# A hybrid diffusion step on eight cores: the first norm's root moved from the inputs of the recurrent products to their results

**Profile.** One profiled execution on the slowest core, in us unless ns is written; L12 is line 12 of the kernel. 1 busy time (PEld: TensorE's weight loads), 2 busy tenths in 40 slices (PEclk: granted clock), 3 DMA queues, 4 the chain that ended last, 5 costly groups with the idle time before them and its releaser, 6 DMA issues.

```text
span 617.7 us, 11655 instructions; the slowest of 8 cores (606.7 to 617.7 us)
## 1 busy us (share of the span) xinstructions
PE 570.4 (92%) x4950; PEld 448.3 (73%) x4950; DVE 404.9 (66%) x598; ACT 319.2 (52%) x508; POOL 14.5 (2%) x32
## 2 busy tenths in 40 slices
PE   5779999999999977989798999969988999998997
PEld 5369789897879856944576777847765887888675
DVE  4878555568758878483874736455767767674864
ACT  4734313842750854832664654345645757654653
POOL 1150000000000000000000000000000000000000
PEclk9859999999999996989999999979999999999999
DMA  8999895594999999994969599799669077746951
GB/s 222 305 331 326 270 282 190 191 305 153 304 353 302 301 318 320 332 297 161 278 228 277 182 321 336 235 312 343 218 194 344 8 274 273 265 145 233 311 208 42
DMA packets 49075, 158.90 MB, mean 257 GB/s; under 512 B 1764, under 2 KB 11364, under 8 KB 42304
## 3 DMA queue, kind: packets, MB, share of 16 engines
q1 hardware_dynamic: 48320, 155.85, 77.7%
q0 software_dynamic: 560, 2.08, 1.0%
q10 hardware_dynamic: 144, 0.24, 0.1%
HBM read 157.50 MB, written 0.66 MB: 256 GB/s over the span
## 4 chain that ended last, share of the span: by engine, by line
PE 40%; DMA 6%; DVE 3%; issue 1%; ACT 1%; DVEq 0%
PE bank L593 9%; PE bank L595 8%; PE bank L594 8%; PE bank L761 5%; DMA ring<-in_l_ffn_w_out 4%; PE bank L664 3%; DMA ring<-in_l_ffn_w_in 2%; DVE w_lo L1479 1%; PE bank L561 1%; PE bank L741 1%; PE bank L588 1%; PE bank L825 1%; PE bank L582 1%; ACT w_hi L1037 1%; PE bank L808 0%
## 5 line engine op out<-in xcount | busy, mean ns | idle before, releaser
L1479 DVE TENSOR_TENSOR w_lo<-ring,w_hi 128x1024 fp32r<-128x1024 f32 (+1 forms) x140 | 157.9, 1161 | 82.9 <-ACT w_hi L1037 82.3
L1037 ACT ACTIVATE w_hi<-ring 128x1024 fp32r<-128x1024 f32 (+1 forms) x140 | 137.0, 1007 | 85.0 <-PE bank L595 32.1
L593 PE MATMUL bank<-w_hi,hT_hi 128*128 128x512 f32 (+1 forms) x192 | 74.5, 388 | 4.0 <-DVE hT_lo L1485 3.3
L595 PE MATMUL bank<-w_lo,hT_hi 128*128 128x512 f32 (+1 forms) x192 | 72.8, 379 | 0.0
L594 PE MATMUL bank<-w_hi,hT_lo 128*128 128x512 f32 (+1 forms) x192 | 72.8, 379 | 0.0
L652 PEld LDWEIGHTS bank<-u,ring 128*128 128x128 f32 x512 | 67.6, 195 | 6.9 <-DMA ring<-in_gate_w 4.8
L652 PE MATMUL bank<-u,ring 128*128 128x146 f32 (+1 forms) x512 | 68.4, 296 | 3.1 <-DMA ring<-in_gate_w 3.1
L593 PE MATMUL bank<-h_hi,ring_split 128*128 128x350 f32 x168 | 59.1, 352 | 0.9 <-DVE h_lo L1351 0.9
L594 PE MATMUL bank<-h_hi,ring_split 128*128 128x350 f32 x168 | 54.2, 323 | 0.0
L595 PE MATMUL bank<-h_lo,ring_split 128*128 128x350 f32 x168 | 54.2, 323 | 0.0
L999 ACT ACTIVATE lru<-bank,vec 128x146 f32<-128x146 f32 (+1 forms) x128 | 38.1, 412 | 20.9 <-PE bank L652 14.2
(11 more groups left out here) (170 smaller groups left out, 795.9 us busy)
## 6 DMA issues: line engine op xcount, KB each, us to landing
ring<-in_l_mod_w SPq DMA_DIRECT2D x20, 2048.0 KB, 15.2
ring<-in_l_ffn_w_in SPq DMA_DIRECT2D x20, 2048.0 KB, 14.5
ring<-in_l_ffn_w_out SPq DMA_DIRECT2D x10, 2048.0 KB, 15.4
ring<-in_gate_w SPq DMA_DIRECT2D x8, 2048.0 KB, 15.9
ring<-in_first_mod_w SPq DMA_DIRECT2D x4, 2048.0 KB, 27.0
h<-in_x_slots SPq DMA_DIRECT2D x8, 525.0 KB, 13.0
ring<-in_l_w_in SPq DMA_DIRECT2D x4, 1024.0 KB, 15.8
ring<-in_l_w_in SPq DMA_DIRECT2D x2, 2048.0 KB, 24.9
```

The lines of the kernel that those rows point to most:

```text
L593: pe.matmul(out, x_hi, hi, start=first, stop=False)
L595: return pe.matmul(out, x_hi, lo, start=False, stop=final)
L1037: act.activation(w_hi[:, i % NSPLIT, 0:n], src, ACT.Copy).then_inc(hi_ready, 1)
L1479: dve.tensor_tensor(w_lo[:, i % NSPLIT, 0:n], src, w_hi[:, i % NSPLIT, 0:n].bitcast(F32), ALU.subtract).then_inc(lo_ready, 1)
```

**Starting point.**

- time, median of 2 runs: 623.22 us (623.07 to 623.37)
- profiled execution: 619.61 us, span 617.7 us on core 1
- spans of the 8 cores: 606.7 to 617.7 us, granted TensorE clock 0.964 to 0.983
- busy over the span: PE 92%, PEld 73%, DVE 66%, ACT 52%, POOL 2%

**Reference program.**

```python
def rms_norm(x, g):
    x32 = x.astype(jnp.float32)
    y = x32 * lax.rsqrt(jnp.mean(x32 * x32, axis=-1, keepdims=True) + EPS)
    return (y * g.astype(jnp.float32)).astype(x.dtype)
...
def rglru_mixer(h, h0, w_in, conv_w, conv_b, wa, ba, wx, bx, lam, w_out):
    z = h @ w_in
    gate_br, rec = jnp.split(z, 2, axis=-1)
    u = centred_depthwise_conv(rec, conv_w, conv_b)
    hf, sf = rglru_direction(u, wa[0], ba[0], wx[0], bx[0], lam[0], h0[:, 0], False)
    hb, sb = rglru_direction(u, wa[1], ba[1], wx[1], bx[1], lam[1], h0[:, 1], True)
    mixed = (hf + hb) * jax.nn.gelu(gate_br.astype(jnp.float32))
    y = mixed.astype(h.dtype) @ w_out
    return y, jnp.stack([sf, sb], axis=1).astype(h.dtype)
...
def layer_forward(x, cond, p, h0):
    sh1, sc1, g1, sh2, sc2, g2 = modulation(cond, p['mod_w'], p['mod_b'])
    h = rms_norm(x, p['mix_pre_g']) * (1.0 + sc1) + sh1
    state = None
    if p['kind'] == 'rglru':
        y, state = rglru_mixer(h, h0, p['w_in'], p['conv_w'], p['conv_b'], p['gate_a_w'], p['gate_a_b'],
                               p['gate_x_w'], p['gate_x_b'], p['lam'], p['w_out'])
    else:
        y = pool_mixer(h, p['pool_w'], p['pool_b'], p['pool_scale'])
    x = x + g1 * rms_norm(y, p['mix_post_g'])
    h = rms_norm(x, p['ffn_pre_g']) * (1.0 + sc2) + sh2
    x = x + g2 * rms_norm(swiglu(h, p['ffn_w_in'], p['ffn_w_out']), p['ffn_post_g'])
    return x, state
```

**Modification.**

- `rec` is now the product of the weights with `h` times the gain, without root and shift. ScalarE copies it, GpSimd multiplies each copied piece (350 columns) by the slots' roots, and VectorE's conv waits for that. The roots are needed only then.
- The shift goes through the same product: column 0 of `h` holds the shift, so `rec[:, 0]` is the shift's product, which is taken as a bias, times the sum of the taps, into the conv's constant. At masked places VectorE adds the bias, multiplies by the mask and takes the bias away again.
- x is loaded between the chunks of modulation weights, two channel tiles at a time; the first chunk and the first recurrent weights come ahead of it. The position products are copied out of PSUM by ScalarE and VectorE in turn, and added to x later by one operation per channel tile.
- The sums of squares, the roots, and their spreading stand among the first products; the last product is that of channel tile 6.
- The window of `h` for the branch product gets root and shift by three more VectorE operations.
- The 16 operations that make the injections are three.

```diff
--- before.py
+++ after.py
@@ -119,7 +121,7 @@
 def items_in_order():
-    mixer = [("rec", 0)] + [("cmod", q) for q in range(CHUNKS)]
+    mixer = [("cmod", 0), ("rec", 0)] + [("cmod", q) for q in range(1, CHUNKS)]
@@ -475,8 +489,6 @@
...
-            for k in range(KT):
-                sp.dma_start(h[:, k, :], a["x_slots"][:, k, :]).then_inc(x_landed[k], 16)
@@ -486,6 +498,9 @@
...
+                if x == ("rec", 0) or x[0] == "cmod" and x[1]:
+                    for t in range(2 * x[1], 2 * x[1] + 2):
+                        sp.dma_start(h[:, t, :], a["x_slots"][:, t, :]).then_inc(x_landed[t], 16)
@@ -529,8 +544,9 @@
...
-                    out, v = claim(pe, ("rstd", j)), slice(32 * j, 32 * (j + 1))
-                    pe.matmul(out[:, 0:t1 - t0], firsts[v, :], token_rstd[v, 0:t1 - t0], start=True, stop=True).then_inc(ready, 1)
+                    out = claim(pe, ("rstd", j))
+                    pe.matmul(out[:, 0:t1 - t0], ident[:, 32 * j:32 * j + 1].to_broadcast([P, P]), token_rstd[:, 0:t1 - t0],
+                              start=True, stop=True).then_inc(ready, 1)
             def chunk_modulation(q):
@@ -601,7 +617,8 @@
                 def product(c, k):
...
-                    first, final, e = k == 0, k == KT - 1, k * LB + j * P
+                    first, e = k == 0, k * LB + j * P
+                    final = k == (KT - 1 if n else KT - 2)
@@ -615,9 +632,10 @@
...
-                        pe.wait_ge(h_ready, k + 1)
...
+                        else:
+                            pe.wait_ge(gained, KT)
@@ -840,29 +858,32 @@
...
-                if k >= 3:
-                    slot_stats(k - 3)
-            for k in range(KT - 3, KT):
-                slot_stats(k)
-            taken(pe, ("pos", 6, 0))
-            warm_up(ones, SHORT_PAUSE, bank[bank_of(("pos", 6, 0))])
-            spread_rstd()
+                if k == 5:
+                    chunk_modulation(0)
+            chunk_columns(0)
+            taken(pe, ("cols", 0))
+            warm_up(ident, PAUSE, bank[bank_of(("cols", 0))])
+            slot_stats(0)
+            slot_stats(1)
             def first_channels(k):
...
-            chunk_modulation(0)
-            chunk_columns(0)
-            warm_up(ident, SHORT_PAUSE, bank[bank_of(("pos", 6, 0))])
+            first_channels(0)
...
+                k = 2 * q
...
-                first_channels(2 * q - 2)
+                slot_stats(k)
...
-                first_channels(2 * q - 1)
+                first_channels(k - 1)
+                slot_stats(k + 1)
+                if q < CHUNKS - 1:
+                    first_channels(k)
+            first_channels(KT - 1)
+            spread_rstd()
...
-            first_channels(KT - 1)
@@ -888,6 +909,17 @@
...
+        def by_act(k, c):
+            return (CT * k + c) % 2 == 1
+        def copy_position(engine, k, c):
+            unit, v = ("pos", k, c), slice(c * CW, (c + 1) * CW)
+            src, out = take(engine, unit)[:, 0:CW], pos_all[:, k, v] if k < KS else rec[:, v]
+            ins = engine.activation(out, src, ACT.Copy) if by_act(k, c) else engine.tensor_copy(out, src)
+            ins.then_inc(freed[bank_of(unit)], 1)
...
         def _(act):
@@ -911,18 +943,28 @@
...
-            act.wait_ge(lam_abs, 1)
-            act.activation(rates[:, 1, :], rates[:, 0, :], ACT.Exp, scale=-1.0).then_inc(lam_exp, 1)
-            act.wait_ge(eps_ready, 1)
-            load_functions(ACT.Sqrt)
...
-                taken(act, ("pos", k, CT - 1))
-                if k >= 4:
-                    act.wait_ge(stat_read, k - 3)
-                act.activation(squares[:, k % 4, :], h[:, k, :], ACT.Square, scale=D ** -0.5).then_inc(squared, 1)
-            act.wait_ge(eps_ready, 1)
-            src = take(act, ("stat",))
-            act.activation(token_rstd[:, :], src[:, 0:TOK], ACT.Sqrt, bias=eps).then_inc(freed[bank_of(("stat",))], 1)
+                if k == 6:
+                    act.wait_ge(lam_abs, 1)
+                    act.activation(rates[:, 1, :], rates[:, 0, :], ACT.Exp, scale=-1.0).then_inc(lam_exp, 1)
+                    act.wait_ge(eps_ready, 1)
+                    load_functions(ACT.Sqrt)
+                for c in range(CT):
+                    if by_act(k, c):
+                        copy_position(act, k, c)
+            def square(k):
+                act.wait_ge(summed, k + 1)
+                if k >= SQUARES:
+                    act.wait_ge(stat_read, k - SQUARES + 1)
+                act.activation(squares[:, k % SQUARES, :], h[:, k, :], ACT.Square, scale=D ** -0.5).then_inc(squared, 1)
+            def round_h(k):
+                act.wait_ge(gained, k + 1)
+                act.activation(h_hi[:, k, :], h[:, k, :], ACT.Copy).then_inc(h_ready, 1)
             def copy_pair(n):
@@ -946,19 +988,19 @@
...
+            for q in range(CHUNKS):
+                square(2 * q)
+                square(2 * q + 1)
+                round_h(2 * q)
+                if 2 * q + 1 < KS:
+                    round_h(2 * q + 1)
+            src = take(act, ("stat",))
+            act.activation(token_rstd[:, :], src[:, 0:TOK], ACT.Sqrt, bias=eps).then_inc(freed[bank_of(("stat",))], 1)
...
-                own = max(t0, j * TOK)
-                act.activation(rstd_cols[:, own:t1], src[:, own - t0:t1 - t0], ACT.Copy).then_inc(freed[bank_of(("rstd", j))], 1)
-            for q in range(CHUNKS):
-                taken(act, ("cols", q))
-                for k in (2 * q, 2 * q + 1):
-                    act.wait_ge(normed, k + 1)
-                    affine = {"scale": cols[:, KT + k:KT + k + 1], "bias": cols[:, k:k + 1]}
-                    act.activation(h_hi[:, k, :] if k < KS else h[:, k, :], h[:, k, :], ACT.Identity, **affine).then_inc(h_ready, 1)
-                    if k < KS and k % 2:
-                        act.wait_ge(h_ready, k + 1)
-                        act.activation(h[:, k, :], h[:, k, :], ACT.Identity, **affine).then_inc(h_whole, 1)
+                own, end = max(t0, j * TOK, FIRST_COL), min(t1, FIRST_COL + USED)
+                ins = act.activation(rstd_cols[:, own - FIRST_COL:end - FIRST_COL], src[:, own - t0:end - t0], ACT.Copy)
+                ins.then_inc(freed[bank_of(("rstd", j))], 1)
...
             def copy_recurrent(n):
@@ -966,9 +1008,6 @@
...
-                    else:
-                        act.wait_ge(normed, KT)
@@ -1194,32 +1233,51 @@
...
+            def injections():
+                dve.wait_ge(const_landed, 16)
+                for side, (out, at) in enumerate(((inject, C_OHF), (inject_right, C_OHB))):
+                    hot = const[:, at:at + 16].rearrange("p (o t) -> p o t", o=1).to_broadcast([P, KT, 16])
+                    state = vec[:, V_STATE + side:V_STATE + 2 * KT:2].rearrange("p (k o) -> p k o", o=1).to_broadcast([P, KT, 16])
+                    ins = dve.tensor_tensor(out[:, :, :], hot, state, ALU.mult)
+                link(ins)
+                link(dve.tensor_tensor(inject[:, :, :], inject[:, :, :], inject_right[:, :, :], ALU.add))
+                taps = vec[:, V_CONVW:V_CONVW + 4 * KT].rearrange("p (k i) -> p k i", i=4)
+                link(dve.tensor_tensor(tap_sum, taps[:, :, 0], taps[:, :, 1], ALU.add))
+                for i in range(2, 4):
+                    link(dve.tensor_tensor(tap_sum, tap_sum, taps[:, :, i], ALU.add))
+            def inverse_of_rates():
+                dve.wait_ge(lam_exp, 1)
+                link(dve.tensor_scalar(rates[:, 3, :], rates[:, 1, :], 2.0, None, ALU.add))
+                dve.reciprocal(rates[:, 3, :], rates[:, 3, :]).then_inc(lam_inverse, 1)
...
+                if k == 6:
+                    injections()
+                for c in range(CT):
+                    if not by_act(k, c):
+                        copy_position(dve, k, c)
+            def add_position(k):
...
-                    unit, v = ("pos", k, c), slice(c * CW, (c + 1) * CW)
-                    src = take(dve, unit)
-                    dve.tensor_tensor(h[:, k, v], h[:, k, v], src[:, 0:CW], ALU.add).then_inc(freed[bank_of(unit)], 1)
-            for j in range(2):
-                link(dve.memset(lru[:, j, :, 0:MARGIN], 0.0))
-            dve.wait_ge(lam_exp, 1)
-            link(dve.tensor_scalar(rates[:, 3, :], rates[:, 1, :], 2.0, None, ALU.add))
-            dve.reciprocal(rates[:, 3, :], rates[:, 3, :]).then_inc(lam_inverse, 1)
-            dve.wait_ge(const_landed, 16)
-            for k in range(KT):
-                ins = dve.tensor_scalar(inject[:, k, :], const[:, C_OHF:C_OHF + 16], vec[:, V_STATE + 2 * k:V_STATE + 2 * k + 1], None, ALU.mult)
-            link(ins)
-            for k in range(KT):
-                ins = dve.scalar_tensor_tensor(out=inject[:, k, :], in0=const[:, C_OHB:C_OHB + 16],
-                                               scalar=vec[:, V_STATE + 2 * k + 1:V_STATE + 2 * k + 2], in1=inject[:, k, :],
-                                               op0=ALU.mult, op1=ALU.add)
-            link(ins)
-            taken(dve, ("stat",))
```

(130 more changed lines are left out.)

**Predicted.** Full DMA queues until about 75 us and TensorE from 45 us were taken as the bound. Lead -3 to -5, +6 to +9 behind, minus 3 to 5 of waits, summed to about +1 us: 624 us, range 614 to 633.

**Effect.** New time over old: 1.0067, so slower.

The ratio of the time after to the time before is 1.0067 (95% interval 1.0039 to 1.0095), so the changed kernel takes about 627.4 us: 4.2 us more. It was forecast at 624 us (614 to 633). The ratio uses undisturbed executions only, and those of the changed kernel took 623.2 to 627.92 us. The profiled execution took 623.2 us, with a span of 621.2 us on core 0. Over all executions that the ratio uses, the mean span of the eight cores was 616.3 us; the kernel before had 613.2 us when it ran beside the first four experiments.

The account below looks back on a forecast made before the run.

Parts of the forecast that it names:

- The chains: Full DMA queues until about 75 us, TensorE busy from 45 us; later VectorE's convs and the scans, which end the mixer.
- The first products end near 66 us, 7 to 9 us earlier: First recurrent tiles: products start with x's first channels, so modulation begins at 66 us instead of 74.86.
- TensorE's next products hang on the load of the second recurrent weights: After the first products: the weights' split waited for a DMA until 71.16 us; TensorE's lead is about 7 us at most.
- The early convs slip against TensorE's lead: Convs before the first gates: they slip 3 to 5 us against TensorE's lead of 7.
- A 350-column piece takes 0.8 to 1.3 us, 1.8 to 3 us are exposed: GpSimd's multiply before each conv: three pieces per channel tile, partly under the copies, 1.8 to 3 us exposed.
- Five more small operations add 1 us to a conv: VectorE in each conv: five more operations at 0.15 us, with their waits, add 1 us.
- The window's norm adds 3 us: VectorE at the window, behind the first gates: three more operations near the present 1.33 us, 3 us.
- the 1.99 us of a 64-column GpSimd operation beside VectorE: Row cited to price GpSimd's multiply: 64 columns take 0.32 us, and 1.99 us beside VectorE.
- +6 to +9 us behind, minus 3 to 5 us of waits: Behind the first gates: convs and window add 6 to 9 us, less VectorE's existing waits before the last scans.
- about +1 us: Whole kernel: the forecast's sum of lead, added work and waits taken up, giving 624 us.
- the lead put in as -3 to -5: After the first gates: what is left of TensorE's lead of 7 us once early convs slip 3 to 5.
- twice 3 to 4 plus 3: Behind the first gates: two convs at 3 to 4 us each and the window's norm at 3 us.

Follow-up runs that it names:

- the first four experiments: Changed kernel with GpSimd multiplying one column, 0.9974; window's three operations out, 1.0052; both and no bias operations, 0.9959; second weights' split behind first conv, 1.0135.

**Why the prediction was right, and where its steps missed.**

The forecast was little change, 624 us in a range of 614 to 633. It came out at a ratio of 1.0067 (1.0039 to 1.0095), about 627.4 us: slower by 4.2 us, inside the range. The chains were the right ones, but that the number held is partly luck: the work added behind the first scan was about 14 us instead of 6 to 9, and the waits which took it up were about 8 us instead of 3 to 5.

The main cause of the slowdown is GpSimd's multiply of the recurrent rows by the roots. With it cut to one column (the roots are then left out of the recurrent branch, the operations and waits stay) the kernel ran at 0.9974 of the time before, with the full multiply at 1.0067: 0.0093, or 5.8 us. It acts on the chain of convs and scans on VectorE that ends the mixer, and in two ways. Of the four convs behind the first scan, every second one waits for it openly: VectorE is idle for 2.98 us ahead of it instead of 1.31. And the multiplies meant to be hidden under the scans slow VectorE: from the scans of tile 0 to those of tile 1 it took 10.72 us instead of 9.17, from tile 2 to tile 3 10.87 instead of 9.18. Doing the same amount of GpSimd work without any conv waiting for it gave 1.0024, so neither part is the whole. With the same multiplies on VectorE and none on GpSimd the ratio was 1.0028.

Step by step:

- "The first products end near 66 us, 7 to 9 us earlier": missed, it was 71.28 us against 74.86, 3.6 us earlier (3.3 us on the mean of the cores). I had the last channels of x landing near 51 us; the addition of the last channel tile waited for its load until 56.52 us, and column values, gains, splits and products followed one another behind it. The byte count was too rough a clock.
- "TensorE's next products hang on the load of the second recurrent weights": right. It landed 2 us later than before (1.4 us on the mean), TensorE waited 2.16 us for the split, and 1.35 us of its lead was left. I still allowed a lead of up to 7 us, which was too much. Of this lead the first scan got 0.4 us on the mean of the cores (126.9 instead of 127.4).
- "The early convs slip against TensorE's lead": right in kind, but they cost the first scan only 0.75 us and not 3 to 5. The conv of tile 3 ended 4.7 us later than before, yet the first scan mostly follows TensorE: before, it started 49.5 to 49.6 us behind TensorE's first product of the second pair on every core. With the change this became 50.3 us on six cores, and with one column multiplied it was back at 49.5 to 49.6 on six. On two cores of each of these kernels it was 51.1 us; there the granted clock from 75 to 90 us was 0.89 and not 1.00. When conv 0 was taken ahead of the weights' split, it ended 7.1 us earlier and the first scan came 4.4 us later, behind TensorE.
- "A 350-column piece takes 0.8 to 1.3 us, 1.8 to 3 us are exposed": 0.8 us, at the low end, and 1.67 us (2.98 less 1.31), under it. The Trainium skill's GPSIMD Engine Reference, section 4.1 Engine selection, puts GpSimd at about half of VectorE's speed for two inputs; the trace agrees, 2.31 us for three pieces against 1.24 us for the whole row on VectorE.
- "Five more small operations add 1 us to a conv": right for one conv, from its first operation to the first tap 1.36 us instead of 0.29. But I counted them for two convs behind the first scan, and there are four. "The window's norm adds 3 us": right, 3.0 us; with its operations left out the scans of tile 4 started 3.5 us earlier.
- The step that was missing is the stretching of VectorE. I read the 1.99 us of a 64-column GpSimd operation beside VectorE as a cost to GpSimd alone, and counted multiplies under the scans as free. They cost 1.6 and 1.7 us in the two scans that have them beside them, together about as much as the two exposed waits. In the stretch of tile 2 both sides grew, VectorE's product of 1,196 columns from 1.40 to 2.02 us and GpSimd's three pieces from 2.31 to 3.49 us. The rows show who pays: the one that starts second. In the kernel before, VectorE had started first:

```profile
31.93 1.96 DVE L1250 TENSOR_TENSOR ring_split<-ring,ring_split 128x1792 fp32r<-128x1792 f32 x1
```

  It kept its usual time (2.02 us for the same split in the changed kernel), and the 1.99 us operation of GpSimd, begun at 32.08, ended 0.18 us behind it. In the changed kernel GpSimd starts just ahead, at 179.40 us against 179.43, and VectorE's product is the one that grows. Beside the scans of tile 0 its second piece, begun at 131.15 us behind VectorE's product, took 1.12 us instead of 0.80. With GpSimd's additions that no conv waits for, a scan of VectorE began at 133.56 us and kept its 1.98 us, and GpSimd's piece, begun at 133.59, took 2.52 us instead of 0.80. The Trainium skill's "Trainium Architecture — The Big Picture", section What this means for kernel authors, calls the port pair that the two engines share an exclusive lock and not a split of bandwidth; these rows agree.
- "+6 to +9 us behind, minus 3 to 5 us of waits": the operations and waits added between the first scan and the scans of tile 4 come to 14 us by the rows: 3.3 in two exposed waits, 4.3 for the five small operations in four convs, 3.2 of stretching, 3.0 for the window and 0.3 in the scans themselves. The scans of tile 4 started 8.1 us later and the first scan 0.4 us earlier, so 5.6 us of this went into waits that VectorE had before, and 2.5 us more before the scans of tile 6 (5.6 us later): 8.1 us, not 3 to 5. The sum of "about +1 us" was 4.9 us short at the mixer's end (5.9 us late): the lead put in as -3 to -5 was -0.4 us at the first scan, the small operations were counted for half of the convs, the stretching was not in the sum, and the waits made up for a part.
- The terms were also added up wrongly. A lead of 7 us less 3 to 5 is 2 to 4, not 3 to 5, and twice 3 to 4 plus 3 is 9 to 11, not 6 to 9. Taken as they stand, the terms give 0 to +6 us and not about +1.

The time rose by less than the mixer's delay: 4.2 us against 5.9. In the profiled executions the difference to before shrinks to 4.4 us at the first split of the feed-forward input, to 3.1 us at the sum behind the first feed-forward stage, and to 2.6 us in the mean span. With one column multiplied the mixer ended 0.3 us later than before in the profiled executions, and their mean spans were alike (612.2 and 612.1 us); over all executions that the ratio uses it was 1.7 us less (611.5 and 613.2 us), so single executions differ by more than that 0.3 us. Which waits behind the mixer take up the delay was not isolated; it stays open.

The new first stage, without what it obliges the later stages to do, pays: with the multiply at one column, and the window's and the bias operations left out, the kernel ran at 0.9959 of the time before, 2.6 us faster. The whole change lost more than that to what it had to add later.

**What to carry to other kernels.**

Moving a scale from the inputs of a product to its results frees the start and charges the consumers; price it where they form the last chain, not where the first product waits. Work handed to GpSimd is not free for being hidden: look for VectorE operations in the same stretch, since the one that starts second is held up, and compare with the one operation it would be on VectorE (here 1.24 us each, ratio 1.0028 instead of 1.0067). And when a lead is forecast, look first for the next load that the engine needs: here it took 2.16 of 3.6 us.

**What was not expected of the hardware.**

In each profile one core of each pair (0 and 1, 2 and 3, 4 and 5, 6 and 7) is slower by some 8 to 15 us, not always the same one. Before the change it was 1, 3, 4 and 7, after it 0, 3, 5 and 6. The spans of the changed kernel:

```profile
core 0: 621.2 us, clock 0.964
core 1: 608.9 us, clock 0.979
core 2: 611.4 us, clock 0.980
core 3: 620.8 us, clock 0.964
core 4: 609.4 us, clock 0.977
core 5: 617.9 us, clock 0.968
core 6: 620.5 us, clock 0.967
core 7: 607.4 us, clock 0.980
```

Most of it arises in the first feed-forward stage. Before the change cores 0 and 1 started its first split at 295.0 and 297.0 us, and the sum behind it at 442.8 and 451.1. Core 1 moved 263 GB/s from 310 to 460 us, core 0 279. That the two share memory bandwidth would fit, but no run tested it. For reading two profiles it means that their slowest cores need not be the same, and that averages over all cores are safer than one core's rows.
